# Experts' output stage: early buffers for the last four tiles of v, picked rows summed from tile 12, next weights one round later

### Which function is being tuned?

```python
def peer(x, w_q, sub_keys_1, sub_keys_2, u_tab, v_tab):
    ...
        top_s, pos = lax.top_k(cand_s, PEER_TOPK)
        idx = jnp.take_along_axis(cand_i, pos, axis=-1)
        g = jax.nn.softmax(top_s, axis=-1)
        u_sel = jnp.take(u_tab, idx, axis=0)
        h = jnp.einsum('bthkd,btd->bthk', u_sel, xb)
        a = (jax.nn.gelu(h.astype(jnp.float32)) * g).astype(xb.dtype)
        return jnp.einsum('bthk,bthkd->btd', a, jnp.take(v_tab, idx, axis=0))
```

### What does the change do?

The four last tiles of v (124 to 127) get buffers of their own (`early_raw`, `early_lo`, in space that is free once all gates are applied), and are loaded in between the second round's tiles; their semaphore is the one on which the identity matrix was loaded, renamed. The last round then loads only four tiles. `SUM_TILE` runs from tile 12 in steps of 110/64 tiles, where it ran from tile 15 in steps of 107/64; the last sum stands at tile 120 in both. Each of the five units of next weights is issued one round of v later. The masks' load and the waits that stand before these loads move with them.

```diff
+EARLY = 4
...
+    early_at = [HOT_AT + D * (2 + i) for i in range(3)] + [FREE_AT + 2 * PAIR_W]
+    early_raw = [view(f"early_raw{i}", w, [D]) for i, w in enumerate(early_at)]
+    early_lo = [view(f"early_lo{i}", w, [D], F32R) for i, w in enumerate(early_at)]
...
+    def v_tile(t, q):
+        n = t - (N_KEYS - EARLY) if isinstance(t, int) else -1
+        return (rows_raw[q], rows_lo[q]) if n < 0 else (early_raw[n], early_lo[n])
...
-    SUM_TILE = [15 + n * 107 // PICKED for n in range(PICKED)]
+    SUM_TILE = [12 + n * 110 // PICKED for n in range(PICKED)]
...
-                rounds = [HALF_TILES // ROWS_RING + n for n in (2, 3, 4, 5, 6, 8)]
-                v_rounds(1, rounds[0])
+                v_load(1, 0)
+                sp.wait_ge(S("gates_applied"), GROUPS)
+                sp.wait_ge(S("hidden_in_table"), MIXED)
+                sp.wait_ge(S("hidden_kept"), 16 * (N_KEYS // ROWS_RING))
+                for n in range(ROWS_RING):
+                    if n < EARLY:
+                        sp.dma_start(early_raw[n][:, :], d_v[N_KEYS - EARLY + n]).then_inc(S("loaded_once"), 16)
+                    if n:
+                        v_load(1, n)
+
+                last = N_KEYS // ROWS_RING - 1
+                rounds = [last - 4, last - 3, last - 2, last - 1, last]
+                v_rounds(2, rounds[0])
                 for n in range(RAW_SLOTS):
...
-                    v_rounds(rounds[n], rounds[n + 1])
+                    if n + 1 < RAW_SLOTS:
+                        v_rounds(rounds[n], rounds[n + 1])
+                for q in range(ROWS_RING - EARLY):
+                    v_load(last, q)
...
-                    act.wait_ge(S(f"u{q}_loaded"), i * 16 + 16 * (N_KEYS // ROWS_RING + 1))
+                    if isinstance(t, int) and t >= N_KEYS - EARLY:
+                        act.wait_ge(S("loaded_once"), 16 + 16 * EARLY)
+                    else:
+                        act.wait_ge(S(f"u{q}_loaded"), i * 16 + 16 * (N_KEYS // ROWS_RING + 1))
...
-                V.tensor_tensor(rows_lo[q][:, :], rows_raw[q][:, :], rows_hi_f[q % V_HI], ALU.subtract).then_inc(S("v_lo_ready"), 1)
+                raw, lo = v_tile(t, q)
+                V.tensor_tensor(lo[:, :], raw[:, :], rows_hi_f[q % V_HI], ALU.subtract).then_inc(S("v_lo_ready"), 1)
```

More of the change, by code:

```diff
@@ L313, in build @@
     key1_parts = lambda b: hot[b][:, 1:3, :, :]
+    PAIR_W = 2 * DENSE + 2 * SEQ
     HOT_AT = FREE_AT + 2 * ROWS_RING * DENSE
@@ L317, in build @@
     V_HI = len(rows_hi)
-    PAIR_W = 2 * DENSE + 2 * SEQ
     a_hi = [view(f"a_hi{i}", w, [2, DENSE], F32R) for i, w in enumerate((ROWS_AT, XT_AT, FREE_AT, FREE_AT + PAIR_W))]
@@ L321, in build @@
     a_hi_f = [t[:, :, :].bitcast(F32) for t in a_hi]
+    early_at = [HOT_AT + D * (2 + i) for i in range(3)] + [FREE_AT + 2 * PAIR_W]
+    early_raw = [view(f"early_raw{i}", w, [D]) for i, w in enumerate(early_at)]
+    early_lo = [view(f"early_lo{i}", w, [D], F32R) for i, w in enumerate(early_at)]
+    assert HOT_AT + D * 5 <= U_AT and 2 * PAIR_W + D <= HOT_AT - FREE_AT
+    def v_tile(t, q):
+        n = t - (N_KEYS - EARLY) if isinstance(t, int) else -1
+        return (rows_raw[q], rows_lo[q]) if n < 0 else (early_raw[n], early_lo[n])
     a_lo = [view(f"a_lo{i}", w, [2, SEQ], F32R) for i, w in enumerate((EXTRA_AT + D, XT_AT + 2 * DENSE, FREE_AT + 2 * DENSE, FREE_AT + PAIR_W + 2 * DENSE))]
@@ L743, in first_cols @@
                     release_when_filled(n + b, (name, b))
-            pe.wait_ge(S("ident_loaded"), 16)
+            pe.wait_ge(S("loaded_once"), 16)
             transposes_of_tokens(0, 0)
@@ L1004, in output @@
                 for c, h in places:
-                    m = mm(out_bank(c, h), both if c else first_hi, half_rows(rows_lo[q], h), start=False, stop=last, skip_group_check=True)
+                    m = mm(out_bank(c, h), both if c else first_hi, half_rows(v_tile(t, q)[1], h), start=False, stop=last, skip_group_check=True)
                 return m
@@ L1564, in _, with v_load @@
                     keep_hidden(i)
+                def v_load(i, q):
+                    sp.wait_ge(S("rows_used"), i * ROWS_RING + (q + 1 - ROWS_RING))
+                    sp.dma_start(rows_raw[q][:, :], d_v[i * ROWS_RING + q]).then_inc(S(f"u{q}_loaded"), 16)
                 def v_rounds(start, stop):
@@ L1568, in v_rounds @@
                         for q in range(ROWS_RING):
-                            sp.wait_ge(S("rows_used"), i * ROWS_RING + (q + 1 - ROWS_RING))
-                            sp.dma_start(rows_raw[q][:, :], d_v[i * ROWS_RING + q]).then_inc(S(f"u{q}_loaded"), 16)
-                rounds = [HALF_TILES // ROWS_RING + n for n in (2, 3, 4, 5, 6, 8)]
-                v_rounds(1, rounds[0])
+                            v_load(i, q)
+                v_load(1, 0)
[10 more added lines that the diff above has]
+                v_rounds(2, rounds[0])
                 for n in range(RAW_SLOTS):
                     if upto >= 5 and n == 0:
-                        sp.wait_ge(S("gates_applied"), GROUPS)
                         sp.dma_start(const[:, MASKS_AT:], d_const[:, MASKS_AT:]).then_inc(S("masks_loaded"), 16)
@@ L1581, in _ @@
                         sp.wait_ge(S("rows_used"), HALF_TILES)
-                        sp.wait_ge(S("hidden_kept"), 16 * (N_KEYS // ROWS_RING))
                         load(UNIT_AT["SV"] + n, free=True)
-                    v_rounds(rounds[n], rounds[n + 1])
+                    if n + 1 < RAW_SLOTS:
+                        v_rounds(rounds[n], rounds[n + 1])
+                for q in range(ROWS_RING - EARLY):
+                    v_load(last, q)
             if upto >= 5:
@@ L1739, in copy @@
                 drain(name, A(dst, o[:, :], ACT.Copy, scale=scale))
-            act.dma_start(const[:, 0:P], d_const[:, 0:P]).then_inc(S("ident_loaded"), 16)
+            act.dma_start(const[:, 0:P], d_const[:, 0:P]).then_inc(S("loaded_once"), 16)
             act.wait_ge(S("warm_ready"), 1)
@@ L1933, in output_round @@
                         act.wait_ge(S("rows_used"), t - (V_HI - 1))
-                    A(rows_hi[q % V_HI][:, :], rows_raw[q][:, :], ACT.Copy).then_inc(S("v_hi_ready"), 1)
+                    A(rows_hi[q % V_HI][:, :], v_tile(t, q)[0][:, :], ACT.Copy).then_inc(S("v_hi_ready"), 1)
                     if first and q == 0:
```

### What did one profiled run look like?

One profiled execution on the slowest core, in us unless ns is written; L12 is line 12 of the kernel. 1 busy time (PEld: TensorE's weight loads), 2 busy tenths in 40 slices (PEclk: granted clock), 3 DMA queues, 4 the chain that ended last, 5 costly groups with the idle time before them and its releaser, 6 DMA issues.

```text
span 1662.8 us, 30337 instructions
## 1 busy us (share of the span) xinstructions
PE 1624.6 (98%) x11334; PEld 1422.1 (86%) x11334; DVE 1101.9 (66%) x1971; ACT 1044.6 (63%) x1910; POOL 1089.0 (65%) x506
## 2 busy tenths in 40 slices
PE   8999999999999999999999999999999999999998
PEld 6888889999888888887787879888888899888887
DVE  5324232998688787688888986455557976755555
ACT  5558653545888888665555657665558845265655
POOL 6974776788766777786776448656577462736463
PEclk9999999999999999999999999999999999999999
DMA  8543444466565556799999945565553411255551
GB/s 311 194 161 127 153 177 178 141 194 194 179 188 179 183 179 188 216 342 347 329 374 403 411 179 178 188 207 187 193 171 117 171 27 57 76 203 192 188 190 75
DMA packets 96116, 330.36 MB, mean 199 GB/s; under 512 B 32928, under 2 KB 33456, under 8 KB 78592
## 3 DMA queue, kind: packets, MB, share of 16 engines
q1 hardware_dynamic: 84544, 295.06, 51.8%
q0 software_dynamic: 11312, 33.68, 5.4%
q10 hardware_dynamic: 144, 0.07, 0.0%
HBM read 322.47 MB, written 5.24 MB: 197 GB/s over the span
## 4 chain that ended last, share of the span: by engine, by line
PE 77%; POOL 7%; DVE 6%; DMA 5%; issue 3%; ACT 2%; DVEq 0%; SPq 0%; ACTq 0%; POOLq 0%
PE bank L940 9%; PE bank L1125 8%; PE bank L946 7%; PE bank L1146 7%; POOL stat L3197 5%; PE bank L1129 4%; PE bank L1269 4%; PE bank L682 4%; PE bank L688 4%; PE bank L683 4%; DMA gathered<-in_v,picked_row 3%; PE bank L943 2%; PE bank L942 2%; POOL gathered L3204 2%; PE bank L711 2%
## 5 line engine op out<-in xcount | busy, mean ns | idle before, releaser
L3160 POOL TENSOR_TENSOR unit_lo<-unit_raw,unit_hi 128x2048 fp32r<-128x2048 f32 (+1 forms) x86 | 338.6, 3957 | 150.2 <-ACT unit_hi L1735 131.6
L3175 POOL TENSOR_TENSOR rows_lo<-rows_raw,rows_hi 128x1024 fp32r<-128x1024 f32 x108 | 261.6, 2423 | 105.0 <-ACT rows_hi L1855 104.7
L3241 POOL TENSOR_TENSOR up_lo<-up_raw,up_hi 128x2048 fp32r<-128x2048 f32 x22 | 110.4, 5018 | 161.6 <-ACT up_hi L2016 127.4
L1934 ACT ACTIVATE rows_hi<-rows_raw 128x1024 fp32r<-128x1024 f32 x128 | 135.5, 1061 | 119.7 <-PE bank L1005 77.5
L1735 ACT ACTIVATE unit_hi<-unit_raw 128x2048 fp32r<-128x2048 f32 x70 | 134.1, 1920 | 66.7 <-PE bank L688 36.8
L940 PE MATMUL bank<-x_lo_hi,rows_hi 128*128 128x512 f32 x688 | 172.3, 392 | 0.0
L1855 ACT ACTIVATE rows_hi<-rows_raw 128x1024 fp32r<-128x1024 f32 x128 | 136.0, 1063 | 53.2 <-PE bank L946 53.0
L2726 DVE TENSOR_TENSOR rows_lo<-rows_raw,rows_hi 128x1024 fp32r<-128x1024 f32 x128 | 158.8, 1256 | 8.8 <-ACT rows_hi L1934 8.6
L1125 PE MATMUL bank<-x_lo_hi,up_hi 128*128 128x512 f32 x640 | 159.9, 392 | 0.1
L946 PE MATMUL bank<-x_lo_hi,rows_lo 128*128 128x256 f32 x1024 | 143.1, 283 | 0.0
L946 PEld LDWEIGHTS bank<-x_lo_hi,rows_lo 128*128 128x128 f32 x1024 | 137.2, 191 | 6.7
(11 more groups left out here) (516 smaller groups left out, 4234.7 us busy)
## 6 DMA issues: line engine op xcount, KB each, us to landing
unit_raw<-in_ring SPq DMA_DIRECT2D x69, 1024.0 KB, 4.9
rows_raw<-in_u SPq DMA_DIRECT2D x128, 512.0 KB, 3.8
rows_raw<-in_v SPq DMA_DIRECT2D x128, 512.0 KB, 6.8
up_raw<-in_up SPq DMA_DIRECT2D x44, 1024.0 KB, 5.1
down_raw<-in_down SPq DMA_DIRECT2D x22, 1024.0 KB, 4.8
unit_raw<-in_ring SPq DMA_DIRECT2D x20, 256.0 KB, 3.5
kept_hidden<-sparse_act SPq DMA_DIRECT2D x16, 256.0 KB, 4.6
const<-in_const SPq DMA_DIRECT2D x1, 1792.0 KB, 14.6
```

What stands on the lines that cost most here:

```text
L1934: A(rows_hi[q % V_HI][:, :], rows_raw[q][:, :], ACT.Copy).then_inc(S("v_hi_ready"), 1)
L3160: return nc.gpsimd.tensor_tensor(unit_lo[SLOT_OF[n]][:, w], unit_raw[SLOT_OF[n]][:, w], hi, ALU.subtract)
L3175: nc.gpsimd.tensor_tensor(rows_lo[q][:, :], rows_raw[q][:, :], rows_hi_f[q % 2], ALU.subtract).then_inc(S("u_lo_by_gpsimd"), 1)
```

### How fast was the old version?

| | before |
|---|---|
| median of 3 runs | 1665.88 us (1664.75 to 1667.79) |
| the profiled execution | 1664.71 us, span 1662.8 us |
| TensorE busy over the span | 1624.6 us (98%) |
| the stage's last matmuls (low halves) | first at 683.6 us, last at 988.0 us |
| DMA between 680 and 990 us | 103.88 MB, mean 335 GB/s |
| granted clock of TensorE | 0.998 of full speed |

### What was expected?

TensorE was taken to set the pace in the experts' output stage, with the sums of gathered rows deciding. Terms: -1 us for v, -1 for the chain's start, about 0 for the rest, so 1664 us, range 1656 to 1672.

### Did it help?

The edit cost 0.76% of the run time.

The changed kernel takes 1680.14 us (median of 8 runs, 1676.35 to 1685.53) against 1666.63 us of the kernel before (8 runs beside it, 1661.7 to 1673.48): ratio 1.0076, 95% interval 1.0059 to 1.0092. It is slower. The profiled execution took 1679.54 us, its span 1677.6 us.

What follows compares the result with a forecast made beforehand.

Steps and rivals of the forecast that it cites:

- The bound: Experts' output stage: TensorE's wait for VectorE's low halves of v, 16.6 us in 17 waits, is the most to win, about 1%.
- Early buffers and later weights: Loads of v in the output stage: early buffers for four tiles and weights one round later bring about 1 us.
- Sums 3 to 5: VectorE's sums under the new fetch order: they come at about the same time but stand three tiles earlier.
- About 6 us lost in the first twenty tiles: Start of the output stage: TensorE loses perhaps 6 us there, with sums standing three tiles earlier.
- The spacing gives as much back later: Later tiles: sum spacing rising from 1.67 to 1.72 tiles absorbs about as much of the later losses.
- a loss that is never given back: Rival: the chain, not the tiles, paces the sums throughout, giving 1670 us; no own chance, slower overall 0.26.

### Why the prediction failed

Below, pick n is GpSimd's fetch of the hidden values number n, row n its gather of the rows of v number n, and sum n VectorE's sum with them, all counted from 0.

**The main cause.** The new list of the sums put GpSimd's fetches into an order in which it stands idle until its own fetches have landed; the start of that order is the main cause of the 1680.14 against 1666.63 us. The change does not touch the lines that order GpSimd's fetches, but row fetches follow the sums' list and the first sixteen picks have fixed places. So rows 0 to 2 slipped ahead of picks 4 to 7 and rows 3 and 4 in among picks 12 to 15, and picks 8 and 16, which wait until all earlier picks have landed, came to stand directly behind picks 7 and 15. GpSimd was idle for 6.0 and 4.1 us, gathered rows came late, VectorE's sums with them, and TensorE behind VectorE. With the first sixteen picks moved in the kernel before and nothing else changed, the time rose to 1.0046 of it (1.003 to 1.0063), some 8 us; with them moved back in the changed kernel it fell from 1.0076 to 1.0025. The new loads alone, with the old list, measured 0.9999. With the start or the whole of the order put back, 1.0025 and 1.0040 are left, 4 to 7 us: what the earlier places of the sums cost then. The two do not simply add up, as the new order with the old places already took 1.0078. The way from GpSimd's idle time to TensorE is read from the traces; no kernel here took the two waits away and kept the order.

**The bound: 16.6 us, the wait of TensorE for VectorE's low halves, as the most to be won.** It was too high. The 16.6 us are waits of the weight loads, which run beside the matmuls. The matmuls themselves waited 9.9 us for low halves, in 8 waits, and TensorE was idle for 10.2 of the 310 us between 680 and 990 us. That TensorE loses time in this stage by waiting for low halves, and VectorE by waiting for gathered rows, held: in the changed kernel the first wait is 21.2 us on the weight loads and 15.5 us on the matmuls, and the chain of waits from 705 to 739 us runs through GpSimd's picks, a gathered row and a sum.

**Early buffers and later weights: about 1 us of gain.** None was measured (0.998 to 1.0019), and 1 us is too little for this interval to show or to exclude. ScalarE's four copies of the early tiles waited for TensorE, not for a load, and from the last sum to the stage's last low-half matmul it took 22.9 us before and 24.0 after.

**Sums 3 to 5 (the fourth to sixth of 64) at about the same time as before, and so no price for the new order.** This step failed. The sums came at 724.4, 728.9 and 737.7 us, against 728.4, 731.2 and 735.2. The kernel before was the wrong measure: with the same loads and the old order, sum 5 comes at 732.0 and sum 12 at 760.9 us, with the new order sum 12 at 764.7 to 766.6. The prediction saw pick 16 behind pick 15, and missed the longer wait, pick 8 behind pick 7; it priced neither for the sums that follow. With only the first sixteen picks moved, the kernel before lost some 8 us (1.0046). The rows for it were there: in the kernel before, the first sixteen picks are mostly issued 1.3 to 2.3 us apart and take 4.8 us in the median to land.

**About 6 us lost in the first twenty tiles.** Of the right size at first: in the changed kernel TensorE multiplies the low half of tile 20 some 5.9 us later than before. But the loss went on, to 9.6 us at tile 30. Between 680 and 760 us TensorE ran 313 matmuls against 346; two take 0.45 us, so the 33 are 7.5 us.

**The spacing gives as much back later.** This step failed too. Between 840 and 960 us TensorE did run without a gap (535 matmuls against 519, 3.6 us won), but between 760 and 840 us it lost 5.0 us more than before (307 against 329). In sum nothing of the early loss came back: the low halves were 9.0 us late at tile 120 and 10.6 us at the last. Whole times say it too: with the old order of fetches and the new places of the sums the kernel took 1.0040 of the time before (1.0022 to 1.0058), where the prediction let the early loss and the later gain cancel. Why nothing came back is not shown. The loss between 760 and 840 us in particular is not special to the new spacing: the kernel with the new loads and the old list, which takes as long as the kernel before, ran 308 matmuls there in its trace. The prediction had named a loss that is never given back as its strongest way to a slower end and put it at 1670 us. The direction was right and the end 10 us short; GpSimd's waits for picks were not part of it.

**What it left out: the clock.** TensorE's granted clock stayed at 1.00 between 720 and 740 and between 800 and 840 us in the kernel before; after the change it is 0.91, 0.86 and 0.97 in the three stretches of 20 us from 720, 800 and 820 us, worth (0.09 + 0.14 + 0.03) x 20 = 5.2 us at full speed. The timeline of TensorE in the changed kernel (two matmuls to a line, the first after a wait):

```profile
731.35 0.74 PE L1014 MATMUL bank<-rows_lo,a_hi 128*128 128x512 f32 x2 [1.95 <-DVE rows_lo L2753]
...
732.42 1.06 PE L1005 MATMUL bank<-rows_hi,a_hi 128*128 128x512 f32 x2
733.28 1.06 PE L1009 MATMUL bank<-rows_hi,a_lo 128*128 128x512 f32 x2
...
736.26 0.62 PE L1005 MATMUL bank<-rows_hi,a_hi 128*128 128x512 f32 x2
736.71 0.62 PE L1009 MATMUL bank<-rows_hi,a_lo 128*128 128x512 f32 x2
```

After waits, of 1.69 us until 714.6 and of 1.95 us until 731.4 among them, a pair takes 0.86 us where it takes 0.45 otherwise: the lower of the two clocks (1.2 against 2.4 GHz), until about 736 us. Around a wait of 3.83 us until 815.8 the same is seen again. In this trace a late row is thus paid twice. But the 5.2 us are not the price of the change. The kernel with the new loads and the old list, as fast as the kernel before, has two such stretches in its trace, worth (0.17 + 0.09) x 20 = 5.2 us as well (columns: PE, PEld, DVE, ACT, POOL; clock; DMA share; GB/s):

```profile
800.00:820.00 20.00, 15.38 (x59) 12.15 (x58) 15.05 (x16) 8.10 (x12) 13.33 (x12) 0.83 0.82 281
...
900.00:920.00 20.00, 15.77 (x62) 12.19 (x61) 15.78 (x17) 8.15 (x13) 13.79 (x12) 0.91 0.95 351
```

Over whole executions the mean granted clock was 0.9944 in the changed kernel's eight and 0.9962 in the 37 of the kernel before that were run beside the other kernels of this document. An estimate from these: 0.0018 x 1680 = 3 us of the 13.5 are the clock's.

**What stays open.** With the old order the early sums still cost 1.0025 to 1.0040, one of the intervals reaching down to 1.0006. The traces fit an account that was not tested further: rows arrive as the ring of three buffers and GpSimd allow (sum 12 at 760.9 us with the old places and 761.6 with the new), so that a sum three tiles, 6.8 us of TensorE's work, further ahead only waits.

### What carries over to other kernels?

When a list of positions is moved, look for every other order that is built from it, and for the constants that do not move with it: here two fixed numbers beside a moved list decided the time. On an engine that issues in order, put other work between an issue and the wait for its landing: where three row fetches had stood in between, GpSimd was idle for 6.0 us without them. Asking for a result earlier brought nothing here, and cost 4 to 7 us with the order of fetches unchanged: look first whether its producer or its consumer sets the time. One profile is one execution: hold a loss that is read from it against a profile of a kernel that is no slower, as with the clock here. And the slack of later stretches must be read there before it is counted on.

### What did the runs show of the hardware?

GpSimd's issue of one indirect DMA takes 0.94 us when VectorE is idle, and up to 3.64 us when it is not. In the changed kernel's trace, of 127 issues between 690 and 970 us, the 9 with no VectorE instruction beside them took 0.94 to 0.95 us, the 7 beside a sum alone (which reads one operand from PSUM) 0.94 to 0.95, one beside the first sum and its small product 0.94, and the 110 beside a subtraction of two operands in SBUF 1.46 us in the mean. GpSimd and VectorE in the timeline of the kernel after:

```profile
801.20 1.22 DVE L2753 TENSOR_TENSOR rows_lo<-rows_raw,rows_hi 128x1024 fp32r<-128x1024 f32 x1
801.20 3.64 POOL L3224 DMA_INDIRECT stat<-kept_hidden,picked_place  x1 [0.31 <-issue]
...
802.34 0.55 DVE L2746 TENSOR_TENSOR a_lo<-table,a_hi 128x384 fp32r<-128x384 f32 x1
...
802.80 1.22 DVE L2753 TENSOR_TENSOR rows_lo<-rows_raw,rows_hi 128x1024 fp32r<-128x1024 f32 x1
...
805.15 0.94 POOL L3224 DMA_INDIRECT stat<-kept_hidden,picked_place  x1 [0.30 <-issue]
```

The issue that begins with VectorE's three subtractions ends at 804.84 us, 0.8 us after the last of them (804.02); the next, with VectorE idle, takes 0.94 us. The Trainium skill, SBUF — State Buffer, section "Who interferes with whom", says that a VectorE instruction with two SBUF inputs contends with a GpSimd instruction that reads SBUF; the trace agrees, if the issue, which takes its 128 offsets from SBUF, counts as such a read (0.94 us against 1.46 in the mean). No experiment here took the subtractions away, so that they hold the issues back is read from the trace and not tested.
